# Work moved between engines and stages in a one-layer decoder step: LC quarters between evictions, H formed by GpSimd, early loads, wider weight loads

## The chip, the cores and the metric

The kernel runs on the 8 cores of one Trainium2 chip. Each core has TensorE (matmul, PE in the profile), VectorE (DVE), ScalarE (ACT), GpSimd (POOL) and SyncE (SP, which here only issues transfers), an SBUF of 128 partitions and a PSUM of 8 banks of 128 x 512 f32. Transfers issued by GpSimd can cast f32 to bf16 on the way. The metric is the time of the slowest core in microseconds. No core waits for another: each takes one prompt sequence of 2048 tokens and 16 sample sequences of 8 tokens, 2176 rows, 17 tiles of 128.

## What is computed

One decoder layer:

```
h = rms_norm(x, norm1_g) * (1 + scale_m) + shift_m;  z = h @ w_in
s5_u, gm_u, gm_v, g_a, g_b = split(z, [512, 512, 512, 1024, 1024])
# S5: 32 groups of 16 channels, 64 complex states each
h_t = a_bar * h_(t-1) + b_bar @ u_t;  y5 = real(C @ h_t) + d * u_t
za = gelu(y5) @ w_s5_glu + b;  y_a = za[:1024] * sigmoid(za[1024:])
y_b = gmlp_gate(gelu(gm_u), gelu(gm_v)) @ w_gm_out
x = x + gate_m * ((sigmoid(g_a) * y_a + sigmoid(g_b) * y_b) @ w_out)
h2 = rms_norm(x, norm2_g) * (1 + scale_f) + shift_f
up = h2 @ w_up;  conv = causal depthwise conv of width 3 over [past, up]
x = x + gate_f * ((gelu(gate) * val) @ w_down);  y = rms_norm(x, final_g)
```

shift, scale and gate come from `silu(c) @ w_ada + b_ada` per sequence. The states at the end and the last rows of `up` are outputs too.

## The kernel before

Five stages follow one another, each a block in which every engine runs its own list of instructions and waits on semaphores; a barrier stands between stages.

**stage_front** (0 to 195 us). x tiles are loaded, ScalarE takes the root mean square (`stats`), VectorE makes a diagonal of its inverse (`diag`), and TensorE multiplies tile by diagonal, which turns and scales it at once (`turn(b)`, four tiles, 8 groups of 4 matmuls over three PSUM banks). ScalarE and VectorE evict alternate groups to `hT` (`evict`). `proj(b)` projects a block to the S5 input. Between these stand the S5 constants: VectorE makes WP (`wp_group`), TensorE turns and multiplies it (`la_kc(i)`), ScalarE copies LA (`la`), VectorE masks KC (`kc`). VectorE further makes LC (`lc_group`, four groups of 4 products of 128x512 and 4 halves of 64x512) and the angles of the rotation tables (`table_angle`, four groups; `factors` prepares them), of which ScalarE takes the sine and SyncE stores them to `scr_tab`. `row(j)` are four rows of 512 of the modulation for later stages, with weights in `wad[1]` that GpSimd loads one after another.

**stage_s5** (195 to 313 us). The prompt is cut into chunks of 8 tokens, 256 chunks. For each of 8 units n (two of 16 state pairs) TensorE makes the chunk sums (`la(n)`) into four PSUM banks, VectorE rotates them by the tables (P, Q), subtracts and adds (M), runs the scan over the chunks (G), rotates back (P, Q) and forms H (bf16, in `HS[q % 2]`), the states ahead of each chunk. After two units a quarter q is ready: TensorE forms y from KC and LC with H (`y_inner`, `y_outer`), ScalarE takes the gelu. `mod(j)` are four further rows of the modulation, whose weights GpSimd loads into one buffer (`load`) and which it finishes (`row`); `past(b)` turns the convolution's past rows; `fin_rows(q)` turns final states. Sample states were loaded and turned at the beginning of this stage (`states`).

**stage_mix** (314 to 606 us) holds the gMLP branch, the GLU and the merge, by the order `SCHED`. **stage_out** (607 to 691 us) holds the output projection, the residual and the second norm, tile by tile: TensorE two groups of 8 matmuls, VectorE adds x, ScalarE squares, VectorE applies gain `gs` and shift `sh`, TensorE turns the rows. **stage_ffn** (691 to 1215 us) runs 22 chunks of 128 columns for tokens 0 to 1023 (part 0; per chunk 32 matmuls), 8 down-projections, 22 chunks for the rest (part 1), 9 down-projections. Up-projection weights go through `NW` slots, loaded by GpSimd (`load_wu`), w_down in 8 pieces between them (`load_wdn`).

## Time and profile before

| | before |
|---|---|
| median of 3 runs | 1216.62 us (1213.63 to 1255.02) |
| profiled execution, its own time | 1216.94 us |
| its span, slowest core (core 2) | 1215.4 us (other cores from 1188.6) |
| TensorE busy | 1043.8 us (86%) |
| VectorE busy | 765.1 us (63%) |
| ScalarE busy | 495.6 us (41%) |
| GpSimd busy | 342.0 us (28%) |

The page cuts the span into 40 slices of 30 us. Its rows of tenths show TensorE's gaps: "2698743399799999989999689899999999997997", with slices 6 to 8 (152 to 243 us) at 4, 3 and 3, the end of the front and the beginning of S5. The granted clock is at half in the second and third of these, and at eight tenths to full in most others. A busy share is a mean over stages with different bounds; what counts is which engine the others wait for in a stage, and that is read from the timelines.

### The profile page before, as it was taken

What the parts mean: (1) busy time and instruction counts of PE and PEld (TensorE: products, weight loads), DVE (VectorE), ACT (ScalarE), POOL (GpSimd) and SP (SyncE); (2) the same over time, 40 slices, a digit from 0 to 9 for tenths busy, and PEclk for the clock granted to TensorE, in tenths of its full rate; (3) what the DMA queues carried; (4) which work ended last, traced back from release to release, by engine and by line L of the source; (5) the groups of instructions that cost most, each with busy time, mean ns of one, the idle gap of its engine ahead of it and who ended that gap; (6) DMA issues with size and microseconds to landing.
All of it is one profiled execution on the core that took longest, in us unless ns stands there. A gap on an engine that the chain in (4) does not pass through costs nothing. (4 is left out here: it accounts for less than half of the span.)

```text
span 1215.4 us, 18949 instructions; the slowest of 8 cores (1188.6 to 1215.4 us)
## 1 busy us (share of the span) xinstructions
PE 1043.8 (86%) x6448; PEld 559.1 (46%) x6544; DVE 765.1 (63%) x1228; ACT 495.6 (41%) x729; POOL 342.0 (28%) x315
## 2 busy tenths in 40 slices
PE   2698743399799989999989699889999999997997
PEld 2576522144556544444444344334444455554443
DVE  5644576879466545555569577557532899997332
ACT  2643431055444434454445354334411555553111
POOL 3000010221410021111002267546322655642222
PEclk9898885578899989999999899999999999999999
DMA  9953256745730073544089999998333866640222
GB/s 156 209 155 54 38 142 139 158 73 104 80 59 1 2 70 40 74 66 48 1 288 251 221 136 132 136 106 82 36 113 112 122 69 64 65 49 17 79 110 98
DMA packets 179499, 120.23 MB, mean 99 GB/s; under 512 B 126404, under 2 KB 163044, under 8 KB 179340
## 3 DMA queue, kind: packets, MB, share of 16 engines
q0 software_dynamic: 148336, 52.47, 40.6%
q1 hardware_dynamic: 31068, 66.53, 17.6%
q8 instruction: 54, 0.88, 0.3%
q14 instruction: 41, 0.34, 0.1%
HBM read 147.28 MB, written 23.61 MB: 141 GB/s over the span
## 5 line engine op out<-in xcount | busy, mean ns | idle before, releaser
L1858 PE MATMUL pp<-hT,gy_region 128*128 128x512 bf16 (+1 forms) x1374 | 309.8, 381 | 13.6 <-DMA gy_region<-w_up 10.0
L1858 PEld LDWEIGHTS pp<-hT,gy_region 128*128 128x128 bf16 x1408 | 136.3, 98 | 178.3 <-issue 19.2
L1870 PE MATMUL pp<-wdn,aT 128*128 128x512 bf16 x733 | 160.8, 379 | 3.2 <-DVEq L2044 2.4
L1762 POOL TENSOR_TENSOR aT<-Cg,Cv 128x1024 bf16<-128x1024 f32 (+1 forms) x44 | 103.3, 2347 | 72.4 <-DVE Cv L1974 40.1
L1870 PEld LDWEIGHTS pp<-wdn,aT 128*128 128x128 bf16 x748 | 73.1, 98 | 90.3 <-issue 2.5
L1158 POOL DMA_DIRECT2D gy_region<-w_up x44 | 41.1, 934 | 166.7 <-DVE xtB L1657 101.3
L1774 POOL TENSOR_TENSOR x1t<-x1t,yt 128x512 f32<-128x512 f32 x34 | 43.0, 1266 | 131.2 <-DVE yt L2011 131.2
L1922 ACT ACTIVATE junk<-x1t 128x1024 bf16<-128x1024 f32 x17 | 18.0, 1056 | 146.2 <-POOL x1t L1774 146.2
L1511 DVE SCALAR_TENSOR_TENSOR tB<-tB,tZ 128x512 f32<-128x512 f32 (+1 forms) x40 | 24.4, 611 | 79.1 <-ACT tZ L1397 79.1
L1895 ACT ACTIVATE Cv<-pp,bcv,wc 128x1024 f32<-128x1024 f32 (+1 forms) x44 | 52.7, 1198 | 52.6 <-PE pp L1858 52.4
L1895 ACT ACTIVATE Cg<-pp,bcv,wc 128x1024 f32<-128x1024 f32 (+1 forms) x44 | 52.8, 1201 | 49.5 <-PE pp L1858 49.4
L1329 PE MATMUL pp<-hT,wga 128*128 128x512 bf16 (+1 forms) x315 | 66.3, 352 | 4.8 <-DMA wyb<-w_gm_out 4.4
L1344 PE MATMUL pp<-hT,wgb 128*128 128x512 bf16 (+1 forms) x313 | 64.5, 346 | 0.4
L1615 PE MATMUL pp<-wo_gated,mergedT 128*128 128x512 bf16 x249 | 58.2, 384 | 2.1 <-PEq L1222 1.6
L2011 DVE TENSOR_TENSOR yt<-pp,gf_bc 128x512 f32<-128x512 f32 x34 | 23.4, 688 | 55.1 <-PE pp L1870 52.7
L1911 ACT ACTIVATE Cg<-Cg 128x1024 f32<-128x1024 f32 (+1 forms) x44 | 46.2, 1049 | 21.7 <-DVE Cg L1974 20.4
L861 PE MATMUL pp<-uT,LA 32*128 32x272 bf16 x256 | 26.9, 389 | 29.9 <-PEq L46 25.1
L1965 DVE SCALAR_TENSOR_TENSOR Cg<-pp,wc,Cg 128x1023 f32<-128x1023 f32 x22 | 28.2, 1282 | 38.6 <-ACT Cg L1895 38.6
L1329 PEld LDWEIGHTS pp<-hT,wga 128*128 128x128 bf16 x320 | 29.1, 99 | 35.6 <-issue 6.2
L1393 ACT ACTIVATE tA<-pp 128x512 f32<-128x512 f32 (+1 forms) x40 | 21.3, 532 | 56.2 <-PE pp L1329 56.2
L1344 PEld LDWEIGHTS pp<-hT,wgb 128*128 128x128 bf16 x320 | 29.0, 98 | 30.2
L284 PE MATMUL pp<-dg,xt 128*128 128x128 f32 x256 | 34.9, 296 | 5.9 <-DVE dg L585 5.9
(326 smaller groups left out, 1884.7 us busy)
## 6 DMA issues: line engine op xcount, KB each, us to landing
gy_region<-w_up POOLq DMA_DIRECT2D x88, 256.0 KB, 5.8
xt<-x SPq DMA_DIRECT2D x17, 512.0 KB, 8.5
xtB<-x SPq DMA_DIRECT2D x17, 512.0 KB, 8.0
x_scratch<-xtB SPq DMA_DIRECT2D x17, 512.0 KB, 9.7
x1t<-x_scratch SPq DMA_DIRECT2D x17, 512.0 KB, 3.2
y<-x1t SPq DMA_DIRECT2D x17, 512.0 KB, 2.6
wad<-w_ada POOLq DMA_DIRECT2D x8, 1024.0 KB, 12.7
wdn<-w_down POOLq DMA_DIRECT2D x8, 704.0 KB, 23.7
```

Source lines behind the costliest of these rows:

```text
L284: ins = e.matmul(pb[g % 3][:, tt * 128:(tt + 1) * 128], xt[t % NX][:, k * 128:(k + 1) * 128], dg[t % NX][:], start=True, stop=True)
L1158: e.dma_start(out=K.wu[n % K.NW][:, :, 0, :], in_=cw(K.wup[:, i * 128:(i + 1) * 128])).then_inc(K.s_wu[n % K.NW], 16)
L1329: ins = e.matmul(pb[0][:, 0:tn], wga[r][:, k, :], hT[:, k, t0:t0 + tn], start=(k == 0), stop=(k == 7))
L1344: ins = e.matmul(pb[1][:, 0:tn], wgb[r][:, k, :], hT[:, k, t0:t0 + tn], start=(k == 0), stop=(k == 7))
L1615: ins = e.matmul(pb[2 * (t % 2) + h], mergedT[:, k, t * 128:(t + 1) * 128], w[:, k, h * 512:(h + 1) * 512], start=(k == 0), stop=(k == 7))
L1762: e.tensor_tensor(aT[:, i, 0:m], Cg[n % 2][:, 0:m], Cv[n % 2][:, 0:m], ALU.mult).then_inc(s_at, 1)
L1774: e.tensor_tensor(x1t[m % 2][:, sl], x1t[m % 2][:, sl], yt[:, sl], ALU.add).then_inc(s_yr, 1)
L1858: ins = e.matmul(ps[:, c0:c0 + n_], W[:, k, half, :], h2T[:, k, t0 + c0:t0 + c0 + n_], start=(k == 0), stop=(k == 7))
L1870: ins = e.matmul(ps[:, h * 512:(h + 1) * 512], aT[:, kc, loc:loc + 128], wdn[:, kc, h * 512:(h + 1) * 512], start=(kc == 0), stop=(kc == 21))
L1895: e.activation(C[:, 0:m], pp[at[un] % 4][:, halo:halo + m], AF.Identity, bias=bcv[:, c:c + 1], scale=wc[:, c, 2:3]).then_inc(s_tap, 1)
L1911: e.activation(Cg[n % 2][:, 0:m], Cg[n % 2][:, 0:m], AF.Gelu_apprx_tanh).then_inc(s_ge, 1)
L1965: e.scalar_tensor_tensor(C[:, 1:NA], ps[:, 0:NA - 1], wc[:, c, 1:2], C[:, 1:NA], ALU.mult, ALU.add).then_inc(s_t1, 1)
```

## The change

The kernel computes the same. Six things move.

1. *Front, VectorE.* `lc_group` and `table_angle` are cut into quarters. LC groups 0 to 2 and the first table stand between the evictions of turns 0 to 3 (`evict(b, quarter, group)`), the fourth LC group and three tables remain at the end. The tables get buffers of their own: pairs of x tiles (`EB`). `wp_group(2)` and `(3)` stand earlier; diagonals are made ahead of KC in rounds 2 and 3, from 4 buffers in place of 8.
2. *Front, TensorE and ScalarE.* Each modulation row stands one place earlier, `row(0)` ahead of the second turn. Statistics of tiles 8 to 16 stand between the evictions of `uT`. The sample states are loaded, turned and computed here (`states_turn`, `states`).
3. *S5, VectorE and GpSimd.* The products rotated back go to `R` and into M's own buffer; M and G change places from unit to unit (`MG`). GpSimd forms H (`sums(n)`), between its loads and rows. VectorE's scan of unit n waits for the sums of unit n-1, whose buffer it overwrites.
4. *S5, TensorE.* `la(2)` stands ahead of `mod(4)`; the past blocks stand one or two units later, and so do their loads.
5. *Mix and out.* Four x tiles and the prompt's gain and shift are loaded in the last third of the mix stage into space that is free by then (`out_buffers`); the out stage has 11 x buffers in place of 7.
6. *FFN.* Two weight slots of 256 columns in place of four of 128; a load at every second chunk. w_down pieces come at every second chunk as well.

The diff, cut to its core:

```diff
@@ stage_front, TensorE
                 turn(0)
+                states_turn()
                 la_kc(2)
                 la_kc(3)
+                row(0)
                 turn(1)
                 proj(0)
-                row(0, 0)
+                row(1)
...
@@ stage_front, ScalarE
-                u_evict(0)
-                row(0)
-                stats(range(8, 12))
+                u_evict(0, range(8, 12))
+                row(1)
...
@@ stage_front, VectorE
-                def evict(b):
+                def evict(b, quarter, group):
                     for k in range(1, 8, 2):
+                        if k > 1:
+                            quarter(group, k // 2 - 1)
...
+                    quarter(group, 3)
...
-                evict(1)
-                wp_group(2)
+                evict(1, lc_quarter, 1)
+                wp_group(3)
+                states()
+                for t in range(8, 12):
+                    diag(t)
                 kc(4)
                 kc(5)
-                for t in range(8, 12):
+                evict(2, lc_quarter, 2)
+                factors()
+                for t in range(12, 16):
                     diag(t)
...
+                e.wait_ge(s_kc, 12)
+                evict(3, table_quarter, 0)
                 diag(16)
@@ stage_s5, GpSimd
+                def sums(n):
+                    q, hp = divmod(n, 2)
+                    T = MG[n % 2]
+                    H = HS[q % 2]
+                    e.wait_ge(s_rot, 2 * n + 2)
+                    if hp == 0 and q >= 2:
+                        e.wait_ge(s_yps, 8 * (q - 1))
+                    e.tensor_tensor(H[:, 2 * hp:2 * hp + 2, 0, 1:256], half(R, 0)[:, :, 0:255], half(T, 1)[:, :, 0:255], ALU.subtract).then_inc(s_HS, 1)
+                    e.tensor_tensor(H[:, 2 * hp:2 * hp + 2, 1, 1:256], half(R, 1)[:, :, 0:255], half(T, 0)[:, :, 0:255], ALU.add).then_inc(s_HS, 1)
@@ stage_s5, VectorE
+                    M, G = MG[n % 2], MG[(n + 1) % 2]
...
+                        if n and ri == 0:
+                            e.wait_ge(s_HS, 2 * n)
+                            e.wait_ge(s_fp, 2 * n)
...
+                    e.tensor_tensor(v4(R), v4(G), Ec, ALU.mult).then_inc(s_rot, 1)
+                    e.tensor_tensor(v4(M), v4(G), Es, ALU.mult).then_inc(s_rot, 1)
@@ stage_mix, SyncE
+            e.wait_ge(s_yg, 17)
+            for t in range(3):
+                e.dma_start(out=K.x_p[t][:], in_=K.x[t * 128:(t + 1) * 128, :]).then_inc(K.s_xp[t], 16)
+            e.wait_ge(s_wos, 7)
...
+            e.dma_start(out=K.gs_p[:], in_=K.modrow[0:1, 2048 + 2 * D:2048 + 3 * D].to_broadcast([128, D])).then_inc(K.s_obc, 16)
@@ up_weights
-    K.NW = 4
+    K.NW = 2
@@ stage_ffn, GpSimd
                 for i in range(22):
-                    load_up(i + NW)
-                    if 2 <= i < 10:
-                        load_wdn(i - 2)
+                    if i % 2:
+                        load_up(i // 2 + NW)
+                    if i % 2 == 0 and 2 <= i < 18:
+                        load_wdn(i // 2 - 1)
                     mult(0, i)
```

How the order moves at three places. TensorE, from the end of the first turn (dg, xt) to the second projection (hT with `wad`, which holds w_in by then); the rows of 17x512 are the modulation rows. Before:

```order
L284 MATMUL pp<-dg,xt 128x128 x32
L237 MATMUL pp<-ident,gy_region 128x128 x8
L244 MATMUL pp<-CP,gy_region 128x128 x8
L237 MATMUL pp<-ident,gy_region 128x128 x8
L244 MATMUL pp<-CP,gy_region 128x128 x8
L284 MATMUL pp<-dg,xt 128x128 x32
L311 MATMUL pp<-hT,wad 128x512 x32
L318 MATMUL pp<-wad,cT 17x512 x8
L237 MATMUL pp<-ident,gy_region 128x128 x8
```

and of the change:

```order
L290 MATMUL pp<-dg,xt 128x128 x32
L325 MATMUL pp<-ident,E 128x32 x16
L243 MATMUL pp<-ident,gy_region 128x128 x8
L250 MATMUL pp<-CP,gy_region 128x128 x8
L243 MATMUL pp<-ident,gy_region 128x128 x8
L250 MATMUL pp<-CP,gy_region 128x128 x8
L333 MATMUL pp<-wad,cT 17x512 x8
L290 MATMUL pp<-dg,xt 128x128 x32
L319 MATMUL pp<-hT,wad 128x512 x32
L333 MATMUL pp<-wad,cT 17x512 x8
```

Sixteen transposes of the states are added, and a modulation row stands ahead of the second turn.

VectorE after the sample's part (wvt from pp is the sample). Before, three of four tables (E) and three LC groups follow, of which this is the first pair:

```order
L672 TENSOR_TENSOR wvt<-pp,modT 128x512 x2
L676 TENSOR_TENSOR hT<-wvt,modT 128x4x128 x2
L457 TENSOR_TENSOR E<-F 128x1024 x2
L577 SCALAR_TENSOR_TENSOR E<-E 128x1024 x2
L558 TENSOR_TENSOR wvt<-APr,CTr 128x512
L558 TENSOR_TENSOR wvt<-APi,CTi 128x512
L558 TENSOR_TENSOR wvt<-APr,nCTi 128x512
L558 TENSOR_TENSOR wvt<-APi,CTr 128x512
L564 TENSOR_TENSOR LC<-wvt 64x2x16x16 x4
```

and of the change, between the evictions of the third turn (an LC group in quarters):

```order
L643 TENSOR_SCALAR hT<-pp,modT 128x512
L578 TENSOR_TENSOR wvt<-APr,CTr 128x512
L578 TENSOR_TENSOR wvt<-APi,CTi 128x512
L643 TENSOR_SCALAR hT<-pp,modT 128x512
L578 TENSOR_TENSOR wvt<-APr,nCTi 128x512
L578 TENSOR_TENSOR wvt<-APi,CTr 128x512
L643 TENSOR_SCALAR hT<-pp,modT 128x512
```

Three of the four LC groups have left the end and stand like this in the turns; tables 1 to 3 and one LC group follow the sample.

GpSimd in the S5 stage, from its first load. Before:

```order
L811 DMA wadB<-w_ada 128x8x512
L814 DMA st_mod_rows<-b_ada 17x512
L811 DMA wadB<-w_ada 128x8x512
L814 DMA st_mod_rows<-b_ada 17x512
L837 DMA wGM<-w_in 128x8x512
L823 TENSOR_TENSOR st_mod_rows<-st_mod_rows 17x512
```

and of the change (HS from R and MG are the sums):

```order
L864 DMA wadB<-w_ada 128x8x512
L867 DMA st_mod_rows<-b_ada 17x512
L897 DMA wGM<-w_in 128x8x512
L893 TENSOR_TENSOR HS<-R_pair,MG_pair 128x2x255
L894 TENSOR_TENSOR HS<-R_pair,MG_pair 128x2x255
L864 DMA wadB<-w_ada 128x8x512
L867 DMA st_mod_rows<-b_ada 17x512
L893 TENSOR_TENSOR HS<-R_pair,MG_pair 128x2x255
L894 TENSOR_TENSOR HS<-R_pair,MG_pair 128x2x255
L876 TENSOR_TENSOR st_mod_rows<-st_mod_rows 17x512
```

The sums of unit 1 stand behind the second load, which waits for `mod(4)` on TensorE.

## Rows read from the trace of the kernel before

**Rows 1.** Span and granted TensorE clock of two cores.
```profile
core 2: 1215.4 us, clock 0.935
...
core 4: 1213.3 us, clock 0.932
```

**Rows 2.** TensorE in the front: start us, length, line, operation, count, [idle before].
```profile
70.33 8.11 PE L284 MATMUL pp<-dg,xt 128*128 128x128 f32 x64 [1.41 <-DVE dg L585]
...
94.60 1.51 PE L237 MATMUL pp<-ident,gy_region 128*128 128x128 f32 x8 [4.62 <-ACT LA L382]
...
100.50 9.74 PE L284 MATMUL pp<-dg,xt 128*128 128x128 f32 x64 [1.41 <-DVE dg L585]
...
133.49 8.11 PE L284 MATMUL pp<-dg,xt 128*128 128x128 f32 x64 [1.41 <-DVE dg L585]
...
195.75 3.81 PE L861 MATMUL pp<-uT,LA 32*128 32x272 bf16 x32 [25.11 <-PEq L46]
```

**Rows 3.** VectorE at the end of the front, same columns.
```profile
184.05 2.55 DVE L457 TENSOR_TENSOR E<-F 128x1024 f32<-128x1024 f32 x2
...
188.79 0.69 DVE L558 TENSOR_TENSOR wvt<-APr,CTr 128x512 f32<-128x512 f32 x1
...
191.20 2.91 DVE L564 TENSOR_TENSOR LC<-wvt 64x512 bf16<-64x512 f32 x4
```

**Rows 4.** VectorE in the S5 stage.
```profile
205.94 0.42 DVE L1035 TENSOR_TENSOR G_pair<-sT,s5small 128x256 f32<-128x256 f32 x1 [3.37 <-ACT sT L984]
...
249.76 1.22 DVE L1060 TENSOR_TENSOR P_pair<-pp,E 128x1024 f32<-128x1024 f32 x1 [10.59 <-PE pp L861]
...
284.45 1.23 DVE L1060 TENSOR_TENSOR P_pair<-pp,E 128x1024 f32<-128x1024 f32 x1 [0.31 <-DVE fin_p L1093]
...
295.06 1.22 DVE L1060 TENSOR_TENSOR P_pair<-pp,E 128x1024 f32<-128x1024 f32 x1 [0.31 <-DVE fin_p L1093]
```

**Rows 5.** TensorE in the S5 stage.
```profile
240.50 1.35 PE L884 MATMUL pp<-ident,past_gy 32*128 32x32 f32 x11 [17.39 <-DMA past_gy<-scv]
...
258.82 2.02 PE L861 MATMUL pp<-uT,LA 32*128 32x272 bf16 x32
...
279.34 2.02 PE L861 MATMUL pp<-uT,LA 32*128 32x272 bf16 x32
...
305.31 1.58 PE L913 MATMUL pp<-HS,LC 128*32 128x272 bf16 x48 [0.55 <-DVE HS L1091]
```

**Rows 6.** VectorE at the beginning of the out stage.
```profile
617.90 0.16 DVE L1669 RECIPROCAL rs_all<-rs_all 128x1 f32<-128x1 f32 x1 [2.98 <-DMA sh_bc<-mod_rows]
...
627.26 0.15 DVE L1669 RECIPROCAL rs_all<-rs_all 128x1 f32<-128x1 f32 x1
```

**Rows 7.** TensorE's weight waits, cores 2, 4 (us, times); queue 715:800; chain.
```profile
  DMA gy_region<-w_up: 10.0, 5
...
  DMA gy_region<-w_up: 6.3, 4
...
q0 software_dynamic: 31916, 10.94, 125.9%
...
772.60 28.60 DMA gy_region<-w_up
```

**Rows 8.** Landing of the front stage's w_ada and w_in loads.
```profile
DMA to landing us min/median/max: 9.6/11.7/25.2
```

**Rows 9.** GpSimd and VectorE side by side; two groups of the page's part 5.
```profile
222.32 1.27 POOL L823 TENSOR_TENSOR st_mod_rows<-st_mod_rows 17x512 f32<-17x512 f32 x1
...
225.30 2.04 POOL L827 TENSOR_TENSOR st_mod_rows<-st_mod_rows,gy_region 17x512 f32<-17x512 f32 x1
...
222.64 2.03 DVE L1080 TENSOR_TENSOR P_pair<-G_pair,E 128x1024 f32<-128x1024 f32 x1
...
226.39 1.49 DVE L1090 TENSOR_TENSOR HS<-P_pair,Q_pair 128x510 bf16<-128x510 f32 x1 [0.17 <-DVE Q_pair L1081]
...
L1774 POOL TENSOR_TENSOR x1t<-x1t,yt 128x512 f32<-128x512 f32 x34 | 43.0, 1266 | 131.2 <-DVE yt L2011 131.2
...
L2011 DVE TENSOR_TENSOR yt<-pp,gf_bc 128x512 f32<-128x512 f32 x34 | 23.4, 688 | 55.1 <-PE pp L1870 52.7
```

335 lines of the change are left out of this document (176 added, 159 removed).

## The prediction

> **What bounds the kernel now.** I read the page first for the spans, then the timeline of each engine through the four stages that the change touches, and counted in each what the slowest chain waits for. The slowest core is core 2 with 1215.4 us; core 4 is 2 us behind it [rows 1]. The launch gave 1216.94 us for this execution, 1.5 us more than the span, and the median of the three runs is 1216.62, so sums made against the trace carry over to the median as they are.
>
> In the front stage the reader should see two things. First, TensorE pauses inside each round: 4.62 us because ScalarE does its row statistics ahead of the LA copy, then 1.41 us for the diagonals; the second turn ends at 78.4, the third begins at 100.50, the fourth at 133.49 and ends at 141.6 [rows 2]. Second, after that turn VectorE alone sets the end: four table angles and four LC groups run one after another to 194.1, and the next stage's first matmul comes at 195.75 [rows 2, 3]. That is 54.1 us from the last turn to the S5 stage, of which TensorE has work for 23.
>
> In the S5 stage VectorE takes the eight units one after another, one in 10.6 us where nothing disturbs it (284.45 to 295.06 is 10.61) [rows 4]. Unit 0 stood 3.37 us for the turned states and then computed the sample states (205.94 to 208.1). Unit 3 stood 10.59 us for TensorE [rows 4], which itself stood 17.39 us for a past block whose transfer was issued late [rows 5]. In the out stage the first normalisation waits for its broadcast rows until 617.90, and tile 2's begins at 627.26, after which a tile comes every 4.1 us [rows 6]. In the FFN TensorE stood 10.0 us on core 2 and 6.3 us on core 4 for up-projection weights [rows 7]; a load issued at 772.60 took 28.60 us to land. The second half of the up-projection is VectorE's, the down-projections are TensorE's; the change leaves both as they are, and the mix stage too (314.4 to 606.9).
>
> **The change, term by term.**
>
> *Front, rounds.* Turning the states adds 16 small transposes (1.2 us, from 11 of the same in 0.83 us) and the first modulation row (8 matmuls, 1.9 us) now stands ahead of the second turn. Part of that covers the 1.41 us wait for diagonals, so this turn ends 1.9 us later, at 80.3. The LC quarters between evictions are 1.3 to 1.45 us each (two products of 0.6, or two halves of 0.73); with the eviction 0.73 that is 2.0 to 2.2 us against TensorE's 1.78 us for two groups. Three PSUM banks take up the difference, and the projection that follows reads an older block, so I cost it at nothing on TensorE; without that cover it is 0.4 us x 3 in each turn. After the turn VectorE owes one eviction and quarter (3.0), the W group (5.4), the states (2.2, six of 0.34) and four diagonals (1.9) before KC: from 80.3 to 92.8. TensorE has projection 6.85, row 1.9 and LA/KC 2.9 to 92 in the same time, if the row's weights are there. They are asked for when row 0 is evicted (about 75.4) and land 11.7 us later in the median, 13 more often than not under load [rows 8]: 88.5 instead of 87.1. The third turn then starts at 96 instead of 100.50 and ends at 104.1 instead of 110.2. In the next round VectorE owes the eviction and quarter, the factors with their first fraction (8.6), a lock wait of 0.9 and the diagonals: it reaches KC at 118, TensorE at 115.7, so VectorE is late by 2.3. Turn 4 runs from 120.6 to 128.7 instead of 141.6. **Gain 12.9 us**, 1.9 given already.
>
> *Front, end.* From 128.7: last eviction, quarter and diagonal (2.5), table 1 (4.9), then VectorE waits for TensorE's sample turn at 138.4 to 139.5, sample to 141.5, table 2 (184.05 to 188.79 is 4.74, with the wait 4.9), one LC group (188.79 to 194.1, 5.3) [rows 3], table 3: 156.7. Before, the last LC group covered the sine and store of the last table; now these stand bare: 1.2 and 2.8, and 1.7 for the barrier. S5 starts at about 162.5: 33.8 us behind the turn instead of 54.1. **Gain 20.3 us.** The front gives 33 in all.
>
> *S5.* Let S be its start. The unit's products no longer wait for states: unit 0 ends its turned products at S+13.2, where before it was at S+18.8 (214.5). H's two sums leave VectorE (1.2) with about 0.5 of waits. What they cost on GpSimd the trace doesn't show; bounds are 1.13 us (a 17x512 sum, less its wait) and 1.27 (128x512) each [rows 9]. I take 1.2, twice per unit. A lock lies on it. In [rows 9] VectorE's product from G, issued at 222.64, ends 1.1 us after GpSimd's op does, and each later GpSimd op begins to work only when VectorE's ends: the two take turns whenever both read two operands in SBUF. P and Q read PSUM, and such ops beside GpSimd run at their own length in the last stage too (0.688 us for 128x512, with GpSimd's residual sums beside them). So H mostly lies beside P and Q, and only the two tiny final-state ops may be caught, for up to 1.1 us. Bounds per unit: 1.7 us gained, or 0.6. [rows 9] show the lock itself; the Trainium skill ("SBUF — State Buffer", Who interferes with whom) says the same of tensor_tensor with both inputs in SBUF, and its "Perfetto Trace Analysis" (Optimizing Scalar/DVE Operations) warns that moving work between these two may not help: by the lock the unit gains 0.6 to 1.7, by the warning nothing.
>
> GpSimd's queue matters more than the lock. sums(1) stands behind load(5), which waits for mod(4), which waits for LA of unit 2: about S+25. sums(3) stands behind load(6) and the second w_in transfer (1.4 and 0.9 us to issue), behind mod(5): S+49.7 instead of S+45.4. TensorE, with rounds of 20.5 us from LA(4) at 258.82 to LA(6) at 279.34 [rows 5], becomes VectorE's equal: unit 2 starts at S+23, unit 3 at S+36.7 (row 4's three ops take the lock three times there), unit 4 at S+49.3 (3.6 us late, for LA(4)), unit 6 at S+71.5, the last H is done at S+92.5. The outer products of the last quarter begin at S+95.0, behind the fourth past block; before at 305.31, S+109.6. **Gain 14.5 us**, 19 if TensorE keeps up, 8 if both locks and row waits add.
>
> *Out.* x and the broadcast rows are there. The first norm can start after two tiles' matmuls, at start+7.9 instead of +11.0 (3.1 us), and of the 1.2 us that tile 2 lost afterwards TensorE returns most. **Gain 4.3 us**; 3.1 to 4.5.
>
> *FFN.* Loads of 256 columns into two slots: a load is issued when a pair of chunks is done and wanted one pair later, 13.8 us, where it was three chunks, 20.7. Demand falls, since w_down comes every second chunk: 1024+704 KB in 13.8 us is 125 GB/s, where 512+704 KB in 6.9 us asked for 176 and the queue moved 10.94 MB in 85 us, 129 GB/s [rows 7]. By that rate a pair lands 7.9 us after issue, plus about 2 for two issues and the start: 10 of 13.8. The piece of w_down behind it ends at 14, in time. So the waits go: **gain 10.0 us on core 2, 6.3 on core 4**; 0 if the margin of 4 us isn't there. GpSimd issues 22 x 2 transfers less (0.9 us each), on nobody's path.
>
> *Sum.* Core 2: 1215.4 - 33 - 14.5 - 4.3 - 10.0 = 1153.6. Core 4, whose weight waits were shorter: 1213.3 - 33 - 14.5 - 4.3 - 6.3 = 1155.2. Core 4 is the slower one then. With 1.5 us around the span 1156.7: I say 1157.
>
> **The rivals.**
>
> *GpSimd is no help (chance 0.22).* VectorE's unit stays at 10.6 us. The final-state ops and M are caught by H every time, sums come late behind waiting loads, row weights come late in the front. For it: in [rows 9] VectorE lost 2.0 us to three small GpSimd ops. Against: P and Q last 2.3 us, as long as H. S5 then gives only what the states and the past block gave, 8 us, the front 28: 1157 + 6.5 + 5 = 1168 to 1169, 1175 where the row weights are 3 us late in two rounds as well. The warning of the Trainium skill ("Perfetto Trace Analysis", Optimizing Scalar/DVE Operations) foretells this course.
>
> *The weights are as late as before (0.08).* The two-slot loads land in 13.8 to 15 us; what the out stage and the lighter w_down give is used up. For it: 28.60 us in [rows 7]. Against: that load stood behind eight pieces of w_down. 1157 + 6 to 16: 1165 to 1173.
>
> *Slower than before (0.02).* The same lateness in all 20 pairs of both halves. The kernel is slower when a pair is late by more than 59/20 = 3 us, that is when it lands 17 us after issue. In the second half the queue is 70% busy with 256-byte writes and lands a 256 KB transfer in 5.0 us in the median, so 17 is far off: at 18 us, 1157 + 20 x 4 = 1237.
>
> *More than forecast (0.06).* VectorE's unit in S5 falls to 9 us and TensorE runs its LA products at the higher clock throughout: 1145.
>
> **How the numbers follow.** Likeliest, 0.62: the sum above, 1157, own range 1148 to 1165. The range for 8 in 10 takes in the first two rivals and the bounds of H, of the row weights and of the FFN: 1144 to 1177. A run of this kernel can tell about 2% from no change, so faster means under 1192: only a mix of rivals (0.05) ends within, and 0.02 beyond.
>
> **What would show it.** Front: S5's first matmul near 162 to 164; third turn's start near 96. S5: VectorE's two rotated products followed by P within 0.5 us (no lock) or 1.5 us (lock); unit 4 waiting 3 to 4 us for LA; the stage from first matmul to the outer products near 95 us. Out: first reciprocal under 9 us after the first matmul. FFN: no wait of TensorE for w_up, down-projection 164 us after the first up-projection matmul (174.3 before). It is wrong if the weight waits come back, if row matmuls in the front stand for more than 3 us, or if the mix stage, at 292.5 us, changes.

## The result and the profile after

The changed kernel takes 0.957 of the time before (95% interval 0.945 to 0.969). Its profiled execution took 1160.11 us, another one 1166.33. The median of all four, 1174.80, contains two executions (1183.28 and 1324.47 us) in which a group of cores had a lower clock and which the comparisons leave out. Built again and run on two other chips, the same kernel took 1163.81 and 1162.09 us in the median, 0.955 of before both times. Forecast were 1157 and a range of 1144 to 1177.

The slowest core is now core 1, where before it was core 2 [rows 1]. Spans and granted clock of the changed kernel:

```profile
core 1: 1158.6 us, clock 0.942
core 2: 1153.4 us, clock 0.948
...
core 4: 1148.0 us, clock 0.951
```

Since another core ends last, comparing the slowest with the slowest mixes the edit with the core. I therefore read from each core's timeline where each stage begins. These are the means over the 8 cores, in us. "S5" is the start of its first LA matmul; "to mix" is from there to the first matmul of the mix stage; "up" is from the first up-projection matmul to the first down-projection matmul.

| kernel | S5 | to mix | mix | out | up | rest | span |
|---|---|---|---|---|---|---|---|
| before | 194.8 | 119.1 | 290.6 | 83.6 | 168.6 | 349.7 | 1206.3 |
| changed | 165.9 | 105.3 | 289.3 | 81.0 | 162.0 | 351.4 | 1154.7 |
| changed, second run | 166.6 | 105.3 | 289.2 | 80.3 | 162.1 | 351.4 | 1154.8 |
| changed, third run | 165.3 | 106.4 | 289.0 | 80.3 | 162.0 | 351.7 | 1154.7 |

Core 2 against itself lost 62.0 us: front 28.2 (forecast 33), S5 to mix 14.1 (14.5), mix 5.9 (0), out 3.4 (4.3), FFN 10.5 (10.0), of which 12.4 in "up" and -1.9 in the rest. The mean over the cores lost 51.6: front 28.9, S5 to mix 13.8, mix 1.3, out 2.6, FFN 4.9 (6.6 in "up", -1.7 in the rest). The mix stage lasts 286 to 296 us on one core or another in the kernels here, and a core that gets a long one tends to end late: core 2 had 292.5 before and 286.6 after, core 1 has 291.8.

The granted clock tells the long mix stages from the short ones. Added up over the stage, five cores of the changed kernel had half the clock for 3.4 us and took 286.4 to 287.4 us; cores 1 and 7 had it for 11.9 us and took 291.8 and 292.7; core 6 had it for 18.4 us and took 295.9. The same holds over the 112 stages of the 14 profiled executions (correlation 0.97). Core 6 and core 2 in this stage (stretch, length, TensorE busy, granted clock, DMA share, GB/s):

```profile
267.60:563.50 295.90, 283.28 (x1943) 0.97 0.40 55
...
272.20:558.80 286.60, 280.10 (x1978) 0.99 0.39 57
```

Why a core stands at the lower clock there more often than another is not shown.

The page of the changed kernel: share of the chain that ended last, the up-projection's group (part 5), the slowest queue (part 3), and landing of the up-projection's weights (part 6).

```profile
PE 39%; DVE 3%; issue 1%; DMA 0%; ACT 0%; POOLq 0%; DVEq 0%; SPq 0%; ACTq 0%
...
L1909 PE MATMUL pp<-hT,gy_region 128*128 128x512 bf16 (+1 forms) x1408 | 309.4, 380 | 1.6 <-PEq L1628 1.6
...
q0 software_dynamic: 102576, 52.47, 35.5%
...
gy_region<-w_up POOLq DMA_DIRECT2D x44, 512.0 KB, 7.8
```

Transfers are at 0% of the chain (4% before), and what the up-projection waits for on core 1 is the barrier, 1.6 us, where 10.0 and 6.3 us of weight waits stood on cores 2 and 4 [rows 7].

TensorE in the front of core 1 (start, length, line, operation, idle before), against [rows 2]:

```profile
58.13 10.25 PE L290 MATMUL pp<-dg,xt 128*128 128x128 f32 x64 [4.79 <-DVE dg L635]
77.01 7.76 PE L290 MATMUL pp<-dg,xt 128*128 128x128 f32 x64
94.70 3.57 PE L333 MATMUL pp<-wad,cT 128*17 128x512 bf16 x8 [3.02 <-DMA wad<-w_ada]
103.88 7.31 PE L290 MATMUL pp<-dg,xt 128*128 128x128 f32 x64
126.65 7.31 PE L290 MATMUL pp<-dg,xt 128*128 128x128 f32 x64
167.50 3.81 PE L935 MATMUL pp<-uT,LA 32*128 32x272 bf16 x32 [11.80 <-PEq L46]
```

The second to fourth turns no longer wait for diagonals, but the first stands 4.79 us for them (1.6 to 5.9 us on the eight cores, 1.6 to 2.2 before), and the second modulation row 3.02 us for its weights. VectorE ahead of that first turn:

```profile
50.71 0.69 DVE L559 TENSOR_TENSOR KC<-pp,bm 128x512 bf16<-128x512 f32 x1 [6.01 <-PE pp L250]
51.32 0.68 DVE L539 TENSOR_TENSOR wvt<-APr,pastT 128x512 f32<-128x512 f32 x1
...
53.72 2.90 DVE L545 TENSOR_TENSOR gy_region<-wvt 64x512 f32<-64x512 f32 x4
56.66 0.44 DVE L524 TENSOR_TENSOR modT<-pp,bg 128x272 f32<-128x272 f32 x1
```

The third W group (51.32 to 56.6) stands between KC and the modulation, whose product TensorE had ready at 53.3.

The S5 stage of core 1, against [rows 4, 5, 9]. First VectorE from the end of unit 0, then GpSimd's load and sums of unit 1, then TensorE:

```profile
181.65 0.16 DVE L1132 TENSOR_TENSOR fin_p<-R_pair,MG_pair 128x2 f32<-128x2 f32 x1
181.73 1.24 DVE L1133 TENSOR_TENSOR fin_p<-R_pair,MG_pair 128x2 f32<-128x2 f32 x1
182.89 1.21 DVE L1110 TENSOR_TENSOR P_pair<-pp,E 128x1024 f32<-128x1024 f32 x1
...
191.76 1.23 DVE L1110 TENSOR_TENSOR P_pair<-pp,E 128x1024 f32<-128x1024 f32 x1
192.90 1.22 DVE L1111 TENSOR_TENSOR Q_pair<-pp,E 128x1024 f32<-128x1024 f32 x1
194.03 3.42 DVE L1098 CAST HS<-sT 128x128 bf16<-128x128 f32 x1
```

```profile
193.40 0.93 POOL L864 DMA_DIRECT2D wadB<-w_ada  x1 [9.22 <-PE pp L945]
194.33 0.54 POOL L867 DMA_DIRECT2D st_mod_rows<-b_ada  x1
194.88 1.27 POOL L893 TENSOR_TENSOR HS<-R_pair,MG_pair 128x510 bf16<-128x510 f32 x1
196.10 1.26 POOL L894 TENSOR_TENSOR HS<-R_pair,MG_pair 128x510 bf16<-128x510 f32 x1
```

```profile
197.50 0.66 PE L987 MATMUL pp<-HS,LC 128*32 128x272 bf16 x8 [4.33 <-POOL HS L894]
...
265.18 1.58 PE L987 MATMUL pp<-HS,LC 128*32 128x272 bf16 x48
```

The second two-column sum takes 1.24 us when GpSimd forms H beside it (0.15 in units where GpSimd does not), and the copy of the sample states 3.42, until both of GpSimd's sums are done. Below, such an operation is called caught. GpSimd's first sum of unit 1 was ready to run at 191.5 and began at 194.88, 3.4 us late, since the engine idled 9.22 us ahead of a load that waits for a modulation row and then issued two transfers; TensorE waited 4.33 us for the result. The last quarter's outer products begin at S+97.7 on core 1, S+96.4 in the mean.

### The profile page after: what moved, and what is told of

It reads as the page before. It is cut to its first block and busy times, and to the rows that moved or that the text cites. A ratio compares the mean times of both kernels' runs of the same rounds, so it can differ in the third digit from the quotient of the medians.

```text
span 1158.6 us, 18962 instructions; the slowest of 8 cores (1148.0 to 1158.6 us)
## 1 busy us (share of the span) xinstructions
PE 1045.8 (90%) x6544; PEld 555.7 (48%) x6544; DVE 760.1 (66%) x1212; ACT 497.6 (43%) x729; POOL 320.9 (28%) x287
## 5 line engine op out<-in xcount | busy, mean ns | idle before, releaser
L1921 PE MATMUL pp<-wdn,aT 128*128 128x512 bf16 x748 | 161.8, 379 | 1.5 <-DVEq L2095 1.5
L1203 POOL DMA_DIRECT2D gy_region<-w_up x22 | 20.5, 933 | 128.8 <-DVE xtB L1707 94.2
L2016 DVE SCALAR_TENSOR_TENSOR Cg<-pp,wc,Cg 128x1023 f32<-128x1023 f32 x22 | 28.2, 1283 | 26.1 <-ACT Cg L1946 26.1
L1448 ACT ACTIVATE tA<-pp 128x512 f32<-128x512 f32 (+1 forms) x40 | 21.4, 534 | 55.3 <-PE pp L1384 55.3
L1065 ACT ACTIVATE gy_region<-pp 128x272 bf16<-128x272 f32 x24 | 32.6, 1398 | 19.6 <-PE pp L987 19.5
## 6 DMA issues: line engine op xcount, KB each, us to landing
wad<-w_ada POOLq DMA_DIRECT2D x8, 1024.0 KB, 14.5
```

Source lines behind the costliest of these rows:

```text
L1065: e.activation(out, pb[y_bank(q, j)][:, 0:NCH], AF.Gelu_apprx_tanh).then_inc(s_y, 1)
L1921: ins = e.matmul(ps[:, h * 512:(h + 1) * 512], aT[:, kc, loc:loc + 128], wdn[:, kc, h * 512:(h + 1) * 512], start=(kc == 0), stop=(kc == 21))
L2016: e.scalar_tensor_tensor(C[:, 1:NA], ps[:, 0:NA - 1], wc[:, c, 1:2], C[:, 1:NA], ALU.mult, ALU.add).then_inc(s_t1, 1)
```

## The experiments

All but the one on the FFN edit the changed kernel. Their stage means, beside those above, come from one profiled execution each:

| kernel | S5 | to mix | mix | out | up | span | ratio to before |
|---|---|---|---|---|---|---|---|
| W group later | 168.1 | 105.4 | 288.8 | 81.0 | 161.9 | 1156.2 | 0.956 (0.953 to 0.959) |
| H on VectorE | 165.9 | 101.6 | 290.7 | 80.6 | 161.9 | 1151.3 | 0.950 (0.947 to 0.953) |
| sums first | 164.9 | 101.4 | 289.6 | 80.8 | 161.8 | 1149.0 | 0.950 (0.947 to 0.953) |
| sums first, no catch | 166.7 | 99.6 | 291.2 | 80.5 | 162.1 | 1151.4 | 0.952 (0.948 to 0.957) |
| LC late | 179.9 | 105.6 | 288.2 | 80.5 | 161.9 | 1167.2 | 0.964 (0.962 to 0.967) |
| FFN alone on before | 196.4 | 119.4 | 290.3 | 83.6 | 161.9 | 1203.0 | 0.991 (0.988 to 0.994) |
| past as before | 169.8 | 112.6 | 291.2 | 79.9 | 161.9 | 1166.5 | 0.960 (0.957 to 0.963) |
| LC 0 first | 165.0 | 105.6 | 291.0 | 79.9 | 162.1 | 1154.7 | 0.954 (0.950 to 0.959) |
| row between | 164.4 | 105.4 | 289.2 | 80.3 | 162.0 | 1152.3 | 0.951 (0.947 to 0.956) |
| four moves | 162.3 | 101.0 | 291.5 | 80.4 | 161.7 | 1147.4 | 0.947 (0.943 to 0.950) |

The start of S5 carries a chance of its own: it differs by 4 to 13 us between the cores of one run, and by 5 us in the mean between runs whose fronts are alike (164.9 to 169.8). For edits in the front I also use the distance from the first turn to S5, which is steadier: 108.3, 108.9 and 107.8 us in the three runs of the changed kernel, 107.8 to 109.3 in all seven runs with its front. For edits in S5 I use the time from S to the last quarter's outer products, 96.4 to 97.5 us in the seven runs with the changed kernel's S5 stage. In the whole kernel's time these edits, LC late apart, differ from the changed kernel by less than 1%, so the readings below rest on the stages.

### The changed kernel again

> The changed kernel once more, as the base for the other runs on this chip. If the profiled execution of 1160.1 us was typical, this one ends within 1156 to 1167 us, S5's first matmul on the slowest core at 164 to 171 us (seven of the eight cores were at 162.0 to 167.6, one at 171.5), and TensorE waits for no up-projection weights. If the slowest core is again another one and its mix stage is the long one (291.7 us where core 2's was 282.1), then the place of the slowest core is set by the mix stage and not by the change.

Ratio 0.955 (0.952 to 0.958), 1163.81 us. The slowest was core 3 with a mix stage of 294.5 us. Core 0's S5 began at 172.3, beyond what I had expected: it stood 5.68 us for the second row's weights. So the long mix stage and the slowest core came together here as well.

### W group behind the modulation

```diff
                 kc(1)
-                wp_group(2)
                 modulation()
...
                 for t in range(4, 8):
                     diag(t)
+                wp_group(2)
                 evict(1, lc_quarter, 1)
```

> Only the third W group is moved: from ahead of the modulation to behind the diagonals of block 1, ahead of that block's evictions. Theory: in the changed kernel TensorE stood 4.79 us for the first diagonals because VectorE did the W group (51.32 to 56.6) although the modulation's product was there at 53.3; with the group moved the modulation starts at 53.4, the first turn 3.3 us earlier, block 1's turn pays about 1 us of it back while the group runs, and S5 starts 2 to 3 us earlier (near 165 on core 1, 1158 us in all). Rival 1: the first turn is late because x and with it the LA copy is late; then the turn starts less than 1 us earlier. Rival 2: what is gained is lost again at the row weights and the KC blocks (VectorE is the one that owes work there, and the group is 5.3 us of it), so S5's start moves by less than 1 us.

The first turn began 1.8 us earlier in the mean (55.8 for 57.6) and S5 about 2 later; from turn to S5 it took 112.3 us, 4.0 more. The second turn lasts 13.6 us in the mean where it lasted 7.8. TensorE, core 5, second turn, now in two pieces:

```profile
76.38 4.19 PE L290 MATMUL pp<-dg,xt 128*128 128x128 f32 x32
84.62 6.30 PE L290 MATMUL pp<-dg,xt 128*128 128x128 f32 x32 [4.05 <-DVE hT L643]
```

With three banks, of which ScalarE and VectorE evict alternate ones, TensorE gets four groups done before it needs VectorE's first eviction; I had put this stall at 1 us, and it was 4.05. Rival 2 holds for this place of the group. Whether the early turn is worth anything at another place was still open (below).

### H back on VectorE

```diff
-    (GpSimd)  e.wait_ge(s_v, 2); sums(0) ... sums(7)
+    (VectorE, unit n, behind the two products turned back)
+                    sums(n)
```

> The changed kernel with H's two sums back on VectorE, ahead of the two final-state sums; the two roles of the M/G buffers, the moved states and everything else stay. GpSimd then has only loads and row sums in this stage. Theory (GpSimd's help is real, and its queue takes part of it back): VectorE's unit is 1.9 us longer where nothing is caught, the two final-state sums are 0.15 us each in every unit, the HS copy is 0.5 us or less instead of 3.42, TensorE does not stand 4.33 us for H; the stage from first matmul to the outer products of the last quarter is 103 to 108 us where the changed kernel has 97.7, so the kernel is 5 to 10 us slower than the changed one. Rival (GpSimd is no help: lock and late sums eat what VectorE saves): the stage is within 1.5 us of 97.7 and the kernel within 2 us of the changed one.

Neither: the stage to the outer products takes 92.8 us in the mean, 3.6 less than with H on GpSimd, and the kernel is 0.5% faster than the changed one on the same chip (medians 1157.86 and 1163.81 us), not slower. VectorE of core 1 at unit 0's end; P of unit 0 was at 176.79:

```profile
186.73 0.15 DVE L1119 TENSOR_TENSOR fin_p<-R_pair,MG_pair 128x2 f32<-128x2 f32 x1
186.80 0.15 DVE L1120 TENSOR_TENSOR fin_p<-R_pair,MG_pair 128x2 f32<-128x2 f32 x1
186.88 1.22 DVE L1097 TENSOR_TENSOR P_pair<-pp,E 128x1024 f32<-128x1024 f32 x1
```

A unit with H in it lasts 10.09 us. It was 10.61 before [rows 4]: the 0.5 us are the waits that the changing roles of M and G remove. From its first P to its last VectorE waits for TensorE nowhere in this run, so it still sets the pace. The mean interval from one P to the next is 10.8 us here and 11.0 in the changed kernel: H costs VectorE 1.2 us per unit, but unit 2, where the copy and the scan were caught, fell from 15.3 to 12.4. My theory had left out what the catches and the late sums cost the changed kernel.

### Sums ahead of the loads

```diff
                 sums(0)
-                load(5)
                 sums(1)
+                load(5)
```
and the same for `sums(3)` with `load(6)`, `sums(5)` with `load(7)`.

> GpSimd's order in the S5 stage: each odd unit's H sums stand ahead of the load of the next row weights (which waits for a modulation row on TensorE) instead of behind it. Theory (the queue costs, not the lock): sums(1) starts at S+24.6 instead of S+27.4 and TensorE's first outer product does not stand 4.33 us for it but about 1.5; sums(3) and sums(5) come 1.5 to 2 us earlier; the stage to the last quarter's outer products takes 95 to 96 us where it took 97.7. Rival (the lock decides, VectorE's chain sets the end whatever the queue does): the outer products start at S+97 to S+98.5, units 2 to 7 start where they did within 0.5 us. Rival 2: the later row weights make TensorE wait for a modulation row: a wait of over 1 us for the weights of row 5, 6 or 7.

The stage takes 92.5 us, 3.9 less, more than I gave it. TensorE stands 1.06 us for H on core 1 in place of 4.33 (0.2 to 1.8 us on the cores). No later row's weights came late (rival 2). With that H on GpSimd is level with H on VectorE (92.8). The reason that it is not better is in VectorE's rows: the last sum of unit 0, now with GpSimd always at work beside it,

```profile
174.77 1.24 DVE L1133 TENSOR_TENSOR fin_p<-R_pair,MG_pair 128x2 f32<-128x2 f32 x1
175.93 1.21 DVE L1110 TENSOR_TENSOR P_pair<-pp,E 128x1024 f32<-128x1024 f32 x1
```

is caught in six of the eight units, and a unit in which nothing else is caught lasts 10 us, as long as one with H in it.

### And nothing caught behind H

```diff
-                    (final-state sums behind the products turned back)
+                    if n:
+                        fin_part(n - 1)      # behind P and Q of unit n
...
-                e.tensor_copy(HS[...], sT[...])      # VectorE
+                e.copy(HS[...], sT[...])             # ScalarE
```

> The order of the run before (each odd unit's H sums ahead of the next load), and besides VectorE never has an op with two operands in SBUF while GpSimd forms H: the two final-state sums of a unit are done behind the next unit's P and Q, and the copy of the sample states into HS is done by ScalarE. Theory (the lock gives back what the moved sums save: with sums first, each of VectorE's units was 10.0 us, 1.1 of it a final-state sum or a later op caught behind H): the final-state sums are 0.15 us each in all units, VectorE's unit is 8.9 to 9.2 us where nothing is late, VectorE waits for TensorE's S instead (1 us or more in most units), TensorE's own round of about 10.2 us per unit becomes the bound, and the stage from first matmul to the last quarter's outer products takes 88 to 91 us, where sums first had 91 to 95 (mean 92.5) and the changed kernel 94.7 to 97.7 (mean 96.4). Rival (a final-state sum is slow by itself, because of its strided operands or the write to fin_p): it is again 1.24 us behind Q, units stay at 10 us. Rival 2 (TensorE bounds the stage already): units of VectorE get shorter, but the stage stays at 92 to 93 us.

VectorE, core 1:

```profile
175.37 1.22 DVE L1117 TENSOR_TENSOR P_pair<-pp,E 128x1024 f32<-128x1024 f32 x1 [4.64 <-DMA E<-scr_tab]
...
183.85 1.22 DVE L1117 TENSOR_TENSOR P_pair<-pp,E 128x1024 f32<-128x1024 f32 x1
...
186.24 0.35 DVE L1106 TENSOR_TENSOR fin_p<-R_pair,MG_pair 128x2 f32<-128x2 f32 x1
186.51 0.15 DVE L1107 TENSOR_TENSOR fin_p<-R_pair,MG_pair 128x2 f32<-128x2 f32 x1
```

The first unit falls from 9.98 to 8.48 us on every core, the mean interval from P to P only from 10.55 to 10.2. The two sums cost 0.35 and 0.15 us here, the first ending with GpSimd's second sum of H, so they are not slow by themselves. The last unit's sums, which still stand behind its turned products, take 0.16 and 1.24 in the same run. That the place beside GpSimd's sums decides, a lock between the two engines, is shown by this. But the stage gains only 1.7 us more (90.8): VectorE now waits 3.15 us for a table on core 1 and 1.8 for TensorE's sums, and on four cores TensorE stands 1.7 to 6.9 us for the weights of the second of this stage's modulation rows. The catches aren't all gone either: GpSimd's row sums still meet the scan or a sum of M in some units. Both theory and rival 2 hold by half. The whole kernel's ratio doesn't resolve this step, which is smaller than its interval.

### LC groups at the end

```diff
-                evict(0, lc_quarter, 0)      # likewise 1 and 2
+                evict(0, lambda *a: None, 0)
...
                 table_angle(1)
+                lc_group(0)
                 sample()
                 table_angle(2)
+                lc_group(1)
+                lc_group(2)
                 lc_group(3)
```

> The changed kernel with LC groups 0 to 2 no longer between the evictions of blocks 0 to 2 but at the end of the front stage, group 0 ahead of the sample's evictions and 1 and 2 ahead of group 3. Theory (the quarters cost TensorE next to nothing in the turns, and each group at the end costs its whole 5.3 us): the first turn takes 9 us instead of 10.1, turns 2 and 3 are unchanged, turn 4 starts 1 to 2 us earlier than in the changed kernel, group 0 fills the 2.5 us for which VectorE waits for the sample's turn, and S5 starts 15.9 - 2.5 - 1 = 12 us later, near 178 (mean of the cores), the kernel 12 us slower than the changed one. Rival (the quarters slow the turns by 0.4 us for each eviction, as two products and an eviction, 2.0 to 2.2 us, are longer than two of TensorE's groups, 1.78): turn 4 starts 4 us or more earlier, and the kernel is only 8 to 9 us slower than the changed one.

From turn 4 to S5 it takes 56.1 us instead of 40.9, 15.2 more; from the first turn to turn 4 it takes 64.6 instead of 67.4, 2.8 less. So the quarters are worth 12.4 us net and cost TensorE 2.8 of the 15.2, hardly inside the turns (9.8, 7.8, 7.5 and 7.3 us in the changed kernel, 9.8, 7.8, 7.3 and 7.3 here; that the first would fall to 9 was wrong) but after them, where VectorE ends later. S5 began 14 us later than in the changed kernel, 1.7 of it because the first turn did.

### The FFN's loads alone, on the kernel before

```diff
-    K.NW = 4
+    K.NW = 2
...
-        (columns i*128 to (i+1)*128)
+        (columns i*256 to (i+1)*256)
```
with the loads' conditions and the pieces of w_down as in the change.

> The kernel before, with nothing but the FFN part of the change: 256-column loads of the up-projection into two slots, pieces of w_down every second chunk. Theory: the waits for w_up go (10.0 us on core 2, 6.3 on core 4, 4 to 6 on the others), the stretch from the first up-projection matmul to the first down-projection matmul, 163 to 174 us before (mean 168.6), is 162 us on every core, and the kernel is 6 to 10 us faster than before. Rival (part of that gain in the changed kernel came from elsewhere, as its first loads are issued in an out stage that is relieved of its own transfers): a wait for w_up of 1 to 3 us stays on some cores and the stretch is 164 to 167 us.

"Up" is 161.9 us, no core waits for weights, and the kernel gains 0.9% (0.65 to 1.2), 8 to 15 us. The gain of this part in "up", 6.7 us in the mean, belongs to it alone. Of that 1.7 us goes again in the rest of the FFN, as in the changed kernel.

### Past blocks as before

```diff
                 la(1)
+                past(0)
+                mod(4)
                 la(2)
-                mod(4)
+                past(1)
                 y(0, range(3))
                 la(3)
-                past(0)
                 y(0, range(3, 8))
```
and so on, with transfers issued at units 3, 4 and 6 instead of 4, 5 and 7. The cut shows that `mod(4)` goes back ahead of `la(2)` as well, so the run tests both moves of item 4 together.

> The changed kernel with the past blocks where they stood before: turned ahead of the quarter whose outer products follow (blocks 0 and 1 in quarter 0, 2 in 1, 3 in 2), their transfers issued one unit earlier. H stays on GpSimd. Theory (the place of the past blocks is a large part of what the S5 stage gained, more than H on GpSimd, which with its order in the queue lost 3.7 us): block 1's transfer is issued at about S+26 behind table and bias transfers, lands 9 to 11 us later, and TensorE stands 5 to 9 us for it at S+36 where in the changed kernel it does quarter 0; unit 3 begins 3 to 6 us later, the stage to the last quarter's outer products takes 100 to 103 us instead of 96.4. Rival (the sums, which are late, set quarter 0 anyway, so the block is free there): the stage takes 96 to 98 us.

TensorE and VectorE, core 0; P of unit 3 is 19.1 us behind that of unit 2:

```profile
207.54 1.35 PE L958 MATMUL pp<-ident,past_gy 32*128 32x32 f32 x11 [10.01 <-DMA past_gy<-scv]
```

```profile
197.64 1.22 DVE L1109 TENSOR_TENSOR P_pair<-pp,E 128x1024 f32<-128x1024 f32 x1 [2.48 <-PE pp L935]
216.75 1.23 DVE L1109 TENSOR_TENSOR P_pair<-pp,E 128x1024 f32<-128x1024 f32 x1 [6.60 <-PE pp L935]
```

From S5's start to the mix stage it takes 112.6 us, 7.3 more (the end of the stage is the comparable mark here, as the fourth block no longer stands ahead of the last outer products). To the last outer products it took 103.8 us where I had put 100 to 103. So half of what the S5 stage gained is the order that was put back, and most of that is the past blocks: VectorE's wait ahead of unit 3, behind block 1, is 7.1 us in the mean (0 in the changed kernel). `mod(4)` has a share, as it stood 4.9 to 11.2 us for its weights where it stands at most 1.8 in the three runs of the changed kernel: ahead of unit 2 VectorE waited 2.4 us in the mean (0.4 in the changed kernel), and on cores 6 and 7 more than ahead of unit 3. How the 7.3 us divide between the two was not run by itself.

### Two moves in the front

```diff
-                kc(1)
-                wp_group(2)
+                lc_group(0)
+                kc(1)
                 modulation()
...
-                evict(0, lc_quarter, 0)
+                evict(0, wp_quarter, 2)
```

> Front stage only: LC group 0 takes the place ahead of the second KC block in which VectorE idles (6.01 us on core 1, 5.29 on core 2), and the third W group, 5.3 us, goes from ahead of the modulation to between the evictions of block 0, where the LC group was. No work is added. Theory (the W group ahead of the modulation cost the first turn 2 to 3.3 us, and moving it later failed only because it stood bare ahead of block 1's evictions, not because the early start is worth nothing): the first turn starts at 54.5 to 56.5 on the mean of the cores, as in the kernel before (54.5), instead of 57.6; nothing gives it back; S5 starts 2 to 3 us earlier, near 163 to 164 on the mean (changed kernel 165.9, and 166.6 when run again). Rival (the rounds are held by other things, the row weights above all, whose transfer starts with the eviction of the row before): the first turn starts earlier, the third does not, and S5 stays within 1 us of 166.

The first turn begins at 54.9, 2.7 us earlier. From there to S5 it takes 110.0 us, 1.7 more; three cores stood 2.6 to 5.5 us for the first row's weights, where none did in the changed kernel. Both hold by half; what is left, 0.9 us in S5's start, is within its chance.

```diff
-                row(1)
                 la_kc(4)
+                row(1)
                 la_kc(5)
```

> Front stage only: the second modulation row's matmuls stand between the two LA/KC pairs ahead of the third turn instead of ahead of both. Theory (row weights that land late cost the third turn): in the changed kernel TensorE stood 1.7 to 5.7 us for them on half of the cores; here the first LA/KC pair (3.8 us) covers that, no core waits more than 2 us, and the cores on which it stood start their third turn 2 to 4 us earlier; mean start of S5 1 to 2 us earlier (165.9 and 166.6 in the two runs of the changed kernel). Rival (VectorE's diagonals and KC blocks are due at the same time, so the wait only changes its name): TensorE waits for the diagonals or KC instead, the mean start of S5 stays.

No core waits over 0.3 us for row weights, and from the first turn to S5 it takes 106.7 us, 1.6 less than the mean of the changed kernel's three runs and 1.1 less than the lowest of the seven with its front. As the theory had it, though with one profiled execution the size is rough.

### The changed kernel and all four moves on one chip

> The changed kernel again, on the chip of the next run, to be its base. Expected: 0.952 to 0.958 of the kernel before; stage to the last quarter's outer products 96 to 97 us and first matmul of S5 at 166 us in the mean of the cores.

> The changed kernel with four moves, none of which adds or removes work: H sums ahead of the loads in GpSimd's queue; final-state sums behind the next P and Q and the HS copy on ScalarE; LC group 0 ahead of the second KC block with the third W group between block 0's evictions; the second modulation row between its two LA/KC pairs. Theory (the moves gain in different places and add up): the stage to the outer products 90 to 91.5 us in the mean (5.5 us less), S5's first matmul at 162.5 to 164 in the mean (2 to 3.5 us less, as sums of 1 to 1.6 for the group and 1.5 to 2 for the row), so the kernel is 7 to 9 us faster than the changed one: 1151 to 1155 us, 0.944 to 0.947 of the kernel before. Rival (the mix stage gives it back: it lasted 290 to 292 us on the mean where the S5 stage was shortened, 286 to 291 in the changed kernel): the kernel is 3 to 5 us faster only, 0.949 to 0.952. Rival 2: with the early first turn the first row's weights are late, as they were by 2.6 to 5.5 us on three cores, and the slowest core gains nothing in front.

The changed kernel took 0.9549 of the time before (0.9523 to 0.9576), the four moves 0.9467 (0.9433 to 0.9500); 1162.09 and 1154.90 us. So the four moves make the kernel 0.9% faster, 7 us. S5 begins at 162.3, 3.0 us earlier than in the changed kernel on this chip, and takes 101.0 to the mix stage, 5.4 less, where no catch alone had 99.6; to the last outer products it takes 92.1 us, beyond the 90 to 91.5 expected. The mix stage took 2.5 us more (291.5). That is the first rival in size, but not its reason: it was as long (291.0, 291.2) in two runs above whose S5 stage was not shortened, and the lower clock goes with it here too (11.0 us of it in the mean, 7.8 in the changed kernel on this chip). Core 3 shows what the later loads cost in S5:

```profile
205.33 3.57 PE L970 MATMUL pp<-wadB,cT 128*17 128x512 bf16 x8 [4.21 <-DMA wadB<-w_ada]
```

A load that stands behind the sums can be late for the next modulation row; the price is 4 us on the core that it hits. Core 2 stood 5.56 us for the first row in the front (rival 2).

## Why the prediction was right and where it was not

**The sum.** 60.2 us were forecast between the slowest cores' spans, 56.8 came (1215.4 to 1158.6). That is luck in part, for errors cancel. For core 2 the sum said 61.8 and 62.0 came, but the front gave 4.8 less than forecast and the mix stage, which was put at nothing, 5.9. In the mean over the cores the sum would be 57.0 (weight waits of 5.2 us), and 51.6 came: the front fell short by 4.1, the out stage by 1.7, S5 by 0.7. And the S5 term was right in size for a reason that is wrong by half.

**Front, rounds: the step that failed in size.** It said that the third turn starts at 96 and the fourth at 120.6; the cores' means are 102.0 and 125.0. Two prices were missing. The third W group's 5.3 us was counted as VectorE's, but its place ahead of the modulation was costed at nothing: the first turn began at 57.6 instead of 54.5. And the LC quarters, of which it says "I cost it at nothing on TensorE", cost 2.8 us, by LC late. The wait for the second row's weights was forecast with 1.4 us; its mean is 1.5, but as 0 on four cores and 1.7 to 4.5 on the others, so the core that ends last can have three times the mean. On cores 1 and 3 (3.02 and 4.5 us) this is beyond the 3 us that the prediction named as a sign of being wrong. Against that the round from third to fourth turn was 1.6 us better than forecast. Together: S5 at 165.9 in the mean where 162.5 was forecast, a front term of 28.9 us in place of 33.

**Front, end.** 41.9 us from the fourth turn's start to S5 forecast, 40.9 measured. Right, the barrier and the bare sine and store included.

**S5: the step that failed in kind.** "H's two sums leave VectorE (1.2) with about 0.5 of waits" was counted as a gain of 0.6 to 1.7 us per unit. The waits go wherever H is formed (unit 10.09 with H on VectorE, 10.61 before), so I put them down to the buffers' roles, which no run changes back. The sums' 1.2 us come back as 1.1 of a caught sum. And GpSimd's queue, of which I had written that it matters more than the lock, costs 3.9 us. H on GpSimd as the change has it makes this stage 3.6 us longer. What filled the term is the order of the past blocks and `mod(4)`, 7.3 us, whose stall of 10.59 us I had read off [rows 4] but never priced by itself; the states (unit 0's turned products end at S+14.0 for S+18.8, 4.8; 5.6 forecast); and 8 times 0.5 of waits. The last two are read from traces and were not run by themselves. These make 16.1; less 3.6 for H, 12.5, of 13.8 measured; where the other 1.3 comes from stays open. The later units were less bound to TensorE than forecast: unit 4 waits 0 to 1.3 us for LA, not 3 to 4.

**The rival "GpSimd is no help".** Its mechanism was the true one in the main (H on GpSimd gave nothing; final-state sums caught, sums late behind waiting loads), its time was not: it gave S5 8 us for the states and past blocks and put the kernel at 1168; they and the waits are worth twice that by the sum above. The Trainium skill ("Perfetto Trace Analysis", Optimizing Scalar/DVE Operations) says that moving operations between VectorE and GpSimd might not help, as they share a port: this kernel's runs agree, 92.8 us with H on VectorE, 92.5 on GpSimd with the queue in order (the 96.4 of the change is that and the queue). They also show how to gain a little from it, 90.8, once the final-state sums and the copy no longer stand beside GpSimd's sums.

**The lock.** Forecast: P follows the turned products within 0.5 us, or within 1.5 if the lock catches. It followed in 1.4 (181.5 to 182.89) where GpSimd was at H, 0.3 where its queue stood elsewhere (units 1 and 4 of core 1). Not forecast: that the copy of the sample states, behind P and Q, is caught by sums that come late, for 3.42 us. This copy reads one operand, so the prediction's condition, both engines reading two, is too narrow. "H mostly lies beside P and Q" holds only if GpSimd starts at once.

**Out.** 4.3 forecast (3.1 to 4.5), 3.4 on core 2, 2.6 in the mean: the wait for the broadcast rows was 2.98 us on core 2 and 0.4 to 3.0 on the others. The first reciprocal came 7.8 us behind the first matmul on three cores, as forecast, and 9.5 on five. Core 1 is one of these (first matmul at 565.72): there the first group of 8 matmuls took 3.6 us, at a granted clock of 0.53, and the next ones 1.73 each.

```profile
575.19 0.15 DVE L1719 RECIPROCAL rs_all<-rs_all 128x1 f32<-128x1 f32 x1
```

**FFN.** No weight waits, as forecast; landing 7.8 us per transfer (7.9 for a pair plus 2 forecast). The stretch was put at 164 and is 162. On five cores (0, 2, 3, 4, 5) 1.8 to 2.4 us more than the waits themselves went. The trace of before shows where they were: between or behind the weight waits these cores did 8 to 10 matmuls at half the clock, core 2 for 3.7 us from 801.6 on, where as many take 2 us at full clock. Cores 1 and 7 had waits but no such stretch, and there no more than the waits went. The stretch of core 2:

```profile
801.60:805.10 3.50, 3.50 (x10) 0.51 1.33 119
```

The 1.7 us that the rest of the FFN gained in length were not forecast: on core 2 they stand at the second half's change to the down-projections (1057.6), 3.4 us at a granted clock of 0.50. The rivals on late weights are out.

**Mix.** The prediction calls itself wrong if "the mix stage, at 292.5 us, changes": it is 289.3 in the mean for 290.6 before, and 291.8 on the core that ends last. I had taken core 2's long stage for the kernel's; it was how long that core had the lower clock, and the means of all kernels here lie within 288 to 291.5.

## What to carry to other kernels

Before an operation is moved to a second engine, read in the order what stands in that engine's queue ahead of it and which wait is in there; here three loads issued behind waits cost 3.9 us, as much as the moved work can be worth. Where one engine's operations hold up another's, moving 1.2 us buys nothing while a small sum or a copy in SBUF, however short, stands beside the moved work; rearrange these first (the first unit went from 10.0 to 8.5 us, the mean from 10.55 to 10.2). Judge an edit by each stage's mean over the cores and look at the clock that each had, before a difference between two cores is given to the edit. And where an edit of many parts has one striking idea, price the plain ones too: the later place of the past blocks and of one modulation row was worth twice what the striking one cost.

## What was not expected of the hardware

A 128x2 sum of 0.15 us takes 1.24 us beside a GpSimd sum, and a 128x128 copy 3.42 us beside two. Weight rows of 256 columns land a 512 KB transfer in 7.8 us; in the same 85 us of the FFN the queue moved about as much as before (10.96 MB, 10.94 before [rows 7]) with two thirds of the packets and a share of 101.8% instead of 125.9%:

```profile
q0 software_dynamic: 21705, 10.96, 101.8%
```

The Trainium skill ("DMA: Bandwidth & Descriptors", Specifications) puts full rate at 512 bytes per piece and more; the pieces doubled here, and the trace agrees in so far as the same bytes took a fifth less of the queue's time; whether the rate would have risen too can't be read, as the kernel asks for no more. And eight cores with one program start their S5 stage at times 10 us apart (162.0 to 171.5): their first turns begin 4.4 us apart (55.3 to 59.7), and the wait for the second row's weights is 0 to 4.5 us.
